# A weight ring of four slots instead of six in a two-block kernel that streams its weights

### What is the reference?

```python
for l in range(DEPTH):                       # first block
    mod_l = silu(c) @ ada_w[l] + ada_b[l]    # shifts, scales and gates
    o = mla_retention_mixer(...) if l % 2 == 0 else s5_mixer(...)
    x = x + gate * o
    x = x + gate * (square(relu(h @ w1)) @ w2)
for l in range(DEPTH):                       # second block
    x = layer_norm(ALPHA * x + 0.5 * swiglu(x, ffn1_w_gate[l], ffn1_w_up[l], ffn1_w_down[l]), ...)
    y = hybrid_mixer(x, w_in[l], ...)
    x = layer_norm(ALPHA * x + y, ...)
    x = layer_norm(ALPHA * x + 0.5 * swiglu(x, ffn2_w_gate[l], ffn2_w_up[l], ffn2_w_down[l]), ...)
```

### What was edited?

The ring has four slots instead of six (32 KB instead of 48 KB in each partition). The loops of `tensor_mlp1` and `vector_mlp1` are written with SLOTS; with four slots they run over the same tiles and banks in the same order as before. In the list of loads of the S5 part `turn_u` stands ahead of the fourth `s5_ends` load, and stood ahead of the sixth. The scratch for DMA descriptors that software writes has its default size instead of 8192 bytes.

```diff
-SLOTS = 6
+SLOTS = 4
@@
     def tensor_mlp1(self, T, tiles):
         n = len(tiles) * P
-        for i in range(D_FF // P // BANKS):
-            for u in range(BANKS // 2):
+        for i in range(D_FF // 256 // SLOTS):
+            for u in range(SLOTS):
                 slot = self.tile_begins(T)
@@ vector_mlp1
-        for i in range(D_FF // P // BANKS):
+        for i in range(D_FF // 256 // SLOTS):
             for b in range(BANKS):
@@
     def list_s5(self):
         self.slots.append("s5_stored")
         for i, gb in enumerate(self.ENDS_ORDER):
-            if i == SLOTS - 1:
+            if i == 3:
                 self.slots.append(range(GB))
@@
-    nc = bacc.Bacc("TRN2", target_bir_lowering=False, num_devices=1, dynamic_dma_scratch_size=8192)
+    nc = bacc.Bacc("TRN2", target_bir_lowering=False, num_devices=1)
```

### What did one profiled run look like?

How to read it: one execution, slowest core, us unless ns; L and a number is a source line. 1 busy time by engine, 2 the same in 40 slices (tenths; PEclk the granted TensorE clock), 3 DMA queues, 4 the chain that set the end, 5 groups by cost and what they waited for, 6 DMA issues and landing times.

```text
span 2469.9 us, 28716 instructions
## 1 busy us (share of the span) xinstructions
PE 2325.0 (94%) x11250; PEld 1535.7 (62%) x11250; DVE 1330.3 (54%) x2570; ACT 423.4 (17%) x933; POOL 205.6 (8%) x396
## 2 busy tenths in 40 slices
PE   6999889999999986899999999989999999988998
PEld 3445554444444443468678866558867876666885
DVE  2136743286465039234548764258767775247775
ACT  2122532001111024310001101231101110132110
POOL 1000001205546120000001000000000000000000
PEclk9999999999999987899999999899999999999999
DMA  8647402324444239444456555324555544614543
GB/s 279 201 150 235 138 18 83 90 68 152 154 150 156 89 94 381 150 125 145 154 182 199 156 171 145 130 86 156 161 179 173 170 146 153 191 37 153 166 142 101
DMA packets 278085, 371.10 MB, mean 150 GB/s; under 512 B 24838, under 2 KB 231168, under 8 KB 273216
## 3 DMA queue, kind: packets, MB, share of 16 engines
q1 hardware_dynamic: 260432, 332.30, 42.2%
q0 software_dynamic: 16752, 36.44, 4.6%
q10 hardware_dynamic: 768, 0.53, 0.1%
HBM read 345.10 MB, written 22.02 MB: 149 GB/s over the span
## 4 chain that ended last, share of the span: by engine, by line
PE 82%; DVE 11%; issue 2%; ACT 2%; DMA 2%; POOL 1%; SPq 0%; DVEq 0%; ACTq 0%; POOLq 0%
PE banks L222 73%; DMA weights<-in_ada_w 1%; PE banks L2734 1%; PE banks L1384 1%; PE banks L449 1%; DVE big L2822 1%; PE banks L3346 1%; PE banks L2087 1%; PE banks L3332 1%; POOL big L1831 1%; PE banks L2497 0%; PE banks L1062 0%; DVE big L2809 0%; PE banks L1418 0%; DVE h_columns L751 0%
## 5 line engine op out<-in xcount | busy, mean ns | idle before, releaser
L222 PE MATMUL banks<-weights,big 128*128 128x256 f32 (+4 forms) x2128 | 576.3, 440 | 9.6 <-DVE big L1076 7.7
L222 PE MATMUL banks<-weights,h_columns 128*128 128x256 f32 (+4 forms) x1664 | 535.2, 477 | 12.8 <-issue 4.8
L222 PEld LDWEIGHTS banks<-weights,big 128*128 128x128 f32 (+2 forms) x2128 | 339.3, 185 | 205.8 <-issue 139.1
L222 PEld LDWEIGHTS banks<-weights,h_columns 128*128 128x128 f32 x1664 | 316.5, 192 | 205.2 <-issue 145.6
L222 PE MATMUL banks<-h_columns,weights 128*128 128x512 f32 (+1 forms) x1024 | 337.9, 490 | 4.2 <-ACTq L2522 2.4
L222 PEld LDWEIGHTS banks<-h_columns,weights 128*128 128x128 f32 x1024 | 195.0, 192 | 133.2 <-issue 116.8
L222 PE MATMUL banks<-big 128*128 128x256 f32 x1040 | 235.5, 383 | 14.2 <-DVE big L2809 8.2
L222 PEld LDWEIGHTS banks<-big 128*128 128x128 f32 x1040 | 199.4, 192 | 43.7 <-issue 9.0
L2856 DVE TENSOR_TENSOR big<-banks,big 128x256 f32<-128x256 f32 x308 | 130.2, 423 | 89.7 <-PE banks L222 84.1
L2153 POOL DMA_DIRECT2D s_inside<-kernel_lags x256 | 127.4, 506 | 42.9 <-ACT statistics L2137 40.6
L2644 DVE TENSOR_TENSOR normed_rows<-weights 128x384 f32<-128x384 f32 x120 | 67.0, 558 | 101.0 <-PE banks L222 98.7
(11 more groups left out here) (478 smaller groups left out, 2290.6 us busy)
## 6 DMA issues: line engine op xcount, KB each, us to landing
weights<-in_mlp_w SPq DMA_DIRECT2D x52, 1024.0 KB, 5.3
weights<-in_ada_w SPq DMA_DIRECT2D x48, 1024.0 KB, 8.9
weights<-in_ffn_w_gate SPq DMA_DIRECT2D x44, 1024.0 KB, 5.4
weights<-in_ffn_w_up SPq DMA_DIRECT2D x44, 1024.0 KB, 5.3
weights<-in_ffn_w_down SPq DMA_DIRECT2D x48, 768.0 KB, 4.3
weights<-in_w_out SPq DMA_DIRECT2D x12, 1024.0 KB, 6.9
weights<-in_mlp_w SPq DMA_DIRECT2D x16, 768.0 KB, 4.2
weights<-in_w_in SPq DMA_DIRECT2D x16, 768.0 KB, 4.5
```

What stands on the lines that cost most here:

```text
L222: ins = T.engine.matmul(out, lhsT, rhs, start=start, stop=stop)
```

### How long did it take before?

| | before |
|---|---|
| median of 3 runs | 2470.9 us (2463.69 to 2472.05) |
| the profiled execution | 2472.05 us, span 2469.9 us |
| PE busy | 2325.0 us (94%) |
| DVE busy | 1330.3 us (54%) |
| ACT busy | 423.4 us (17%) |
| POOL busy | 205.6 us (8%) |
| share of PE in the chain that ended last | 82% |
| HBM read, mean rate of all DMA | 345.10 MB, 150 GB/s |
| mean granted clock | 0.973 |

### What was expected?

TensorE, busy 94% of the span, was taken as the bound; 5 us at four joints, 2 us in S5 from-state blocks and 2 us for S5 end and compression tiles sum to 9 us, giving 2480 us, range 2469 to 2492.

### What happened to the run time?

The kernel now needs 1.1% more time.

| | before | after |
|---|---|---|
| median | 2471.1 us (four runs) | 2491.95 us (2490.83 to 2496.79) |
| ratio, 95% interval | | 1.0106 [1.0093, 1.0118] |
| span of the profiled execution | 2469.9 us | 2492.8 us |
| PE busy | 2325.0 us | 2333.4 us |
| DVE, ACT busy | 1330.3, 423.4 us | 1330.3, 423.4 us |

The changed kernel is 21 us slower, just inside the range and more than twice the 9 us forecast. The 34 executions of it on record have a median of 2495.6 us (2490.51 to 2499.7), so the four of the table lie at the lower end. Every compute engine runs the same instructions in the same order; only SyncE's list has `turn_u` two loads earlier.

The account below looks back on a forecast made before the run.

Parts of the forecast that it names:

- No work changes, only waits: Whole kernel: no matmul, byte or vector operation goes away, so all that can move is waiting.
- Where the stream of ada weights (those of the shifts, scales and gates) is the limit, nothing: TensorE's 27.8 us of waiting for ada weights: three megabytes in flight keep the stream as full as five; 0 added.
- Inside the 44 feed-forward units, nothing: Up load lands 5.3 us after issue, 1.7 us before VectorE's weight sum starts, so the units cost nothing.
- Four joints: Start of a feed-forward: up tile comes late for VectorE's first weight sums, 1.3 us on the path; four give 5 us.
- S5 from-state blocks: Eight blocks take about 9.4 us; the fourth, loaded when the first starts, is wanted 3.5 us later: about 2 us waiting.
- S5 end tiles and compression tiles, 2 us in all: S5 end tiles and mixers' compression tiles, consumed about as fast as one megabyte lands: 2 us added.
- the sum: The forecast's added waiting over joints, S5 from-state blocks, and S5 end and compression tiles: 9 us, giving 2480 us.
- The way to no loss that was named: Fewer loads in flight each land a microsecond or more sooner, joints fit, time stays 2472 us; within 0.3%: 0.42.

### Why the forecast had the direction right and the size wrong

The main cause of the 21 us: with four slots instead of six a load is issued three tiles ahead of its use instead of five, and where TensorE uses up a tile sooner than one can land, three tiles are not enough. The worst such places are the two stretches where the hybrid mixers of the second block compress keys and values. Four tiles are used up in 3.10 us, 0.78 us each, while a load of this kind (576 KB) lands in 4.4 us. Matched matmul by matmul, TensorE loses 7.1 and 5.7 us there, 12.8 of the 22.9 us between the two traces. Holding back only these loads and the next two, 12 in all, with six slots of memory, cost 9.3 us (ratio 1.0036 [1.0020, 1.0051]); holding back all but these gave 2486.0 us, where holding back every load gave 2503.0 us. By these three readings they make 9 to 17 us.

Part of the loss is waiting and part is slower matmuls. Span less TensorE's busy time rose by 14.5 us in the changed kernel, and by 14.5 to 17.5 us in all four profiled kernels with every load three tiles ahead; it rose by 8.2 us with only the 12 loads held back and by 8.4 us with all but these. So about half of the waiting falls on the compression. The busy time of the same matmuls rose by 8.4 us in the changed kernel's trace, but fell by 0.2 us in a second trace of the same kernel, which was 16.2 us longer than before: that part comes and goes with the clock.

- **No work changes, only waits: right.** VectorE and ScalarE are busy for the same 1330.3 and 423.4 us, and with six slots of memory and every load held back to three tiles ahead the kernel took 2503.0 us, ratio 1.0111 [1.0085, 1.0137], with ring memory and descriptor scratch as before. That TensorE's matmuls would not take longer either was implied, and did not hold (last point).
- **Where the stream of ada weights (those of the shifts, scales and gates) is the limit, nothing: nearly right.** TensorE's wait for them went from 27.8 to 28.8 us. One new wait of 1.9 us stands in the attention part of the first block, where 2.2 us are lost before the S5 part.
- **Inside the 44 feed-forward units, nothing, as the up tile lands 1.7 us before VectorE's sum of it: right.** The up tile is issued 7.0 us ahead of the sum, lands in 5.3 us, and TensorE keeps the same lateness from one end of the units to the other.
- **Four joints, where a feed-forward begins and its up tile comes 1.3 us too late, 5 us in all: right.** They took 0.9, 1.9, 1.6 and 0.3 us in the changed kernel. Holding back only the first tiles of the four feed-forwards cost 3.3 us (1.0014 [1.0004, 1.0024]).
- **S5 from-state blocks (products from the carried state), a fourth tile wanted 3.5 us after its issue, 2 us: too much.** TensorE lost 0.8 us there, 0.2 of it waiting for the load. The forecast took one pace for all eight blocks; in the changed kernel the first three took 5.35 us, at a granted clock of 0.53 from 1001 to 1012 us, so the tile was wanted just when it landed.
- **S5 end tiles and compression tiles, 2 us in all: the step that failed.** The reason given was that they are used up about as fast as a megabyte lands. For the S5 part that came near: the end tiles go at one in 2.9 us, with three waits of 3.3 us in all. The four inside tiles behind them, which the forecast does not name, are used up in 1.05 us each and brought two waits, 3.6 us. Of the 5.9 us lost over both kinds 4.0 came back, since TensorE's wait for the ada weights behind them got shorter. For the compression tiles no row was read. They are used up five to six times faster than they land, and the kernel before already waited 2.5 us for the projection tile behind them. The forecast had up to 2 us for both kinds; the compression alone took 3.9 and 3.2 us of added waiting in the two mixers, and 12.8 us with the slower matmuls.
- **The clock was not in the sum.** In the first of these stretches the granted clock fell to 0.50, the 1.2 GHz level, inside a new wait of 2.55 us, and stayed there for 10 us, over 1.54 us of matmuls, a second wait of 3.88 us and the first half of the product behind it. The same matmuls then took 12.0 instead of 8.8 us. So 3.9 us of added waiting became 7.1 us. (In layer 1 the matmuls of this stretch ran partly at the low clock before the change too, so there the loss is 5.7 us.) The Trainium skill, "TensorE: Matmul & The Clock Gate", section "HAM oscillation — how this bites in real kernels", describes this pattern: short bursts of matmuls between waits for loads leave the next burst at the low clock. The trace agrees: the matmuls behind the first wait ran at 0.50.

The way to no loss that was named, loads that land a microsecond sooner when fewer are in flight, did not come: an up tile lands in 5.3 us before and after.

What stays open: with all loads but the 12 held back the kernel lost 13 us, where the same places cost 10 us in the changed kernel's trace. The difference lies before the S5 part, in it, and in a stretch of layer 1 where only the matmuls took longer (3.4 us); why the first block lost 1.4 to 6.9 us by 900 us in kernels with the same distance was not settled. The scatter of these kernels comes with the mean granted clock (0.965 to 0.974 in the profiled executions). What the earlier place of one transfer of the turned input in SyncE's list does by itself was not tried. Whether the smaller descriptor scratch makes the low clock more frequent was not settled (2499.2 against 2491.2 us, intervals that overlap).

### What carries over to other kernels?

A ring's depth is to be judged at the place where its tiles are used up fastest, not at the average rate: divide the landing time of a load by the shortest time in which the consumer goes through a tile, and look for the stretches where the result is larger than the tiles ahead. Then look at what stands behind such a stretch. Behind the compression nearly all of the loss stayed (0.5 of 7.1 us came back in the next 100 us); in the S5 part, where TensorE next waits for the stream anyhow, 4.0 of 5.9 us came back. To the wait belongs what the clock may take from the matmuls behind it, here 3.2 us on 3.9. And when two kernels are compared, span less TensorE's busy time tells the waiting from the clock: it differed by 3.0 us between kernels whose spans differed by 15.7 us.

### What was not expected of the hardware?

The granted clock fell to 0.50 inside a wait of 2.55 us and stayed there for ten microseconds, in a kernel whose mean granted clock is 0.97. A wait of such a length does not always do it: in the kernel before, the clock stayed at 1.00 over the wait of 2.53 us in the same place of layer 0, and was at 0.50 behind the wait of 2.23 us in layer 1. And where the clock falls varied between kernels that run the same compute instructions in the same order: the mean granted clock was 0.974 and 0.968 in the changed kernel with the large and the small scratch, at spans of 2486.1 and 2497.4 us.
